# A decoder layer on 8 cores: most weights in plain fp32 in two column halves, instead of split in two parts

## The diff under test

Only k, v weights are still split. All others (q, gates, compression, output, gate, up, down) are multiplied as they were loaded, in plain fp32. The stationary operand is then 64 tokens wide, and the output is cut in two column halves: one goes to partitions 0 to 63 of a bank, the other to 64 to 127. The core's own tokens are kept in reversed order. The folds drop out, transposes take their place. Of k, v the two v of group A are computed token-major, so they need no transposing. Attention runs in 16 doubles (two heads' pairs at once, on the two halves of the partitions) with 3 score and value lags, among output units. Gate and up columns of one block share a unit. Places for loads are 10 at first and grow to 23 as tiles come free. `w_down` is read in two column passes. The biases take two loads instead of eight each, and are asked for behind the second of the last four k, v units; the compression weights are ordinary units.

```diff
-RING = 7
+RING = 10
+
+EXTRA = {"x3a": ("unit", LAST_KV), "x3b": ("unit", LAST_KV), "hi1": ("unit", LAST_KV), "kv_c": ("blocks", 1),
+         "x0a": ("unit", UNIT_AT["cmp", 1, 1]), "x0b": ("unit", UNIT_AT["cmp", 1, 1]),
+         "k_t": ("attend", LAST_W + 1), "x1a": ("attend", LAST_W + 1), "x1b": ("attend", LAST_W + 1),
+         "v_tok": ("attend", LAST_W + VALUE_LAG),
+         "x2a": ("attend", N_DOUBLES - 1 + TURN_LAG), "x2b": ("attend", N_DOUBLES - 1 + TURN_LAG),
+         "hi0": ("attend", N_DOUBLES - 1 + VALUE_LAG)}
+PLACES = list(range(RING)) + list(EXTRA)
...
+            for load in STREAM:
+                if load == BIAS_LOAD:
+                    sp.wait_ge(unit_done, done_at("kv", 2, 1))
+                    for r in range(2):
+                        sp.dma_start(bias[HEAD_DIM * r:HEAD_DIM * (r + 1), :, :], bass.AP(
+                            tab_dram, r * TAB, [[1, OWN], [2 * TAB, 8], [1, SEQ]])).then_inc(bias_in, 16)
...
-            def row_unit(w, dsts, lhs, first, last):
-                wh, wl = by_tile(w)
-                kt, n = unit_shape(w)
-                n = min(n, BANK)
-                for i in range(kt):
-                    for c, dst in enumerate(dsts):
-                        cs = slice(BANK * c, BANK * c + n)
-                        mm(dst, lhs(i), wh[:, i, cs], first and i == 0, False)
-                        done = mm(dst, lhs(i), wl[:, i, cs], False, last and i == kt - 1)
-                done.then_inc(unit_done, 1)
...
+            def ff_unit(w, b, u):
+                pe.wait_ge(*arrived(("w", w)))
+                if u == 0 and b >= 2:
+                    pe.wait_ge(rows_made, b - 1)
+                if b == 0:
+                    pe.wait_ge(x2_scaled, 1 + u // 4)
+                    if u == 0:
+                        pe.wait_ge(masked, N_DOUBLES)
+                for i in range(2):
+                    for h in range(2):
+                        done = mm(banks[ff_bank(b)][OWN * h:OWN * (h + 1), :], act2[:, u, i, :],
+                                  slot(("w", w))[:, HALF_D * i + BANK * h:HALF_D * i + BANK * (h + 1)],
+                                  u == 0 and i == 0, u == 7 and i == 1)
+                done.then_inc(unit_done, 1)
...
+    steps += [("gates", 0), ("q_turn", 0), ("compressed", 1), ("attend", 0)]
+    unit(*KV_UNITS[13])
...
+    order = list(range(8, 16))
+    for x in range(N_SWA, ATT_STEPS):
+        steps.append(("attend", x))
+        if x in (9, 11, 12, 13, 14, 15, 16, 17):
+            unit("out", order.pop(0))
+    for c in range(8):
+        unit("out", c)
```

More of the change, by code:

```diff
@@ L90 @@
 TAB = TAB_NSA + TAB_SWA
[L94 to L114, removed]
+DOUBLES = [("b", 0, p) for p in range(4)] + [(b, j, p) for b in "swc" for j in range(2) for p in range(2)]
+N_SWA = 4
+N_DOUBLES = len(DOUBLES)
+LAST_S = N_SWA + 3
+LAST_W = N_SWA + 7
+PROBS = 4
+TURN_LAG, VALUE_LAG, HEADS_LAG = 2, 3, 4
+ATT_STEPS = N_DOUBLES + HEADS_LAG
+VECS = [("g_ffn", KT), ("b_kv", 10), ("b_q", KT), ("pos", 2 * CMP_LEN), ("w2k", 2 * P), ("w2v", 2 * HEAD_DIM),
+        ("sink", 8), ("b_gate", N_GATES // 2)]
+CONSTS = [("ident", P), ("fold", P), ("ones", P), ("valid", 1), ("mask_k", SEQ), ("mask_c", N_CMP)]
 def columns(parts):
@@ L126, with unit @@
 CONST_AT, N_CONST = columns(CONSTS)
+KV_UNITS = [("kv", 0, part) for part in range(4)] + [("b", part) for part in range(2)] + \
+    [("kv", g, part) for g in (1, 2) for part in range(4)]
+PIECES = [range(0, 1), range(1, 2), range(2, 4)]
 def schedule():
     steps, units = [], []
-    def unit(*of, split=True):
+    def unit(*of):
         steps.append(("unit", len(units)))
         units.append(of)
[L139 to L206, removed]
@@ L219, in schedule, with kv, q @@
[L219 to L226, removed]
+    def kv(i, also=()):
+        unit(*KV_UNITS[i])
+        steps.extend(also)
+        if i + 2 < len(KV_UNITS):
+            steps.append(("split", i + 2))
+    def q(blk, parts):
+        for part in parts:
+            unit("q", blk, part)
+    steps += [("split", 0), ("split", 1)]
+    kv(0)
@@ new lines, in schedule @@
+    steps.append(("tables", 0))
+    kv(1)
+    kv(2)
+    steps.append(("spread", 0))
+    kv(3)
+    steps += [("kv_out", n) for n in range(4)] + [("turn_rstd", 0)]
+    kv(4)
+    kv(5)
+    steps += [("kv_out", 8), ("kv_out", 9)]
+    kv(6)
+    steps.append(("turn_vb", 0))
+    kv(7)
+    q(1, (0, 1))
+    kv(8)
+    q(1, (2, 3, 4))
+    kv(9)
+    q(1, (5, 6, 7))
+    steps += [("kv_out", n) for n in range(4, 8)] + [("q_scale", 1)]
+    kv(10, [("blocks", 0)])
+    steps.append(("q_turn", 1))
@@ new lines, in schedule @@
+    q(0, (0, 1, 2))
+    kv(11, [("blocks", 1)])
+    q(0, (3, 4, 5))
+    unit("cmp", 0, 0)
+    unit("cmp", 0, 1)
+    steps.append(("gelu", 0))
+    kv(12)
+    steps.append(("turn_hidden", 0))
+    unit("cmp", 1, 0)
+    unit("cmp", 1, 1)
+    steps += [("gelu", 1), ("compressed", 0)]
+    q(0, (6, 7))
+    steps += [("q_scale", 0), ("turn_hidden", 1)]
+    unit("gate")
+    steps += [("gates", 0), ("q_turn", 0), ("compressed", 1), ("attend", 0)]
+    unit(*KV_UNITS[13])
+    last_kv = steps.pop()[1]
@@ new lines, in schedule @@
+    for t in range(TT):
+        steps += [("v_tile", t)] + ([("attend", t + 1)] if t + 1 < N_SWA else [])
+    steps += [("v_out", t) for t in range(TT)]
+    order = list(range(8, 16))
[5 more added lines that the diff above has]
+        unit("out", c)
+    steps += [("x2", 0), ("x2", 1), ("x2_turn", 0), ("x2_turn", 1)]
+    for b in range(FF_BLOCKS):
+        for u in range(8):
+            unit("ff", b, u)
+            if b == 0 and u == 3:
+                steps.append(("x2_sum", 0))
+            if b and u == 1:
+                steps.append(("h", b - 1))
+        steps.append(("rows", b))
@@ L227 @@
+    for c in range(2):
+        for v in range(DOWN_UNITS):
+            unit("down", c, v)
+            if c == 0 and v == 1:
+                steps.append(("h", FF_BLOCKS - 1))
+            if c == 1 and v == 1:
+                steps.append(("y", 0))
+    steps += [("y", 1), ("final", 0)]
+    return steps, units, last_kv
+SCHEDULE, UNITS, LAST_KV = schedule()
 N_UNITS = len(UNITS)
 UNIT_AT = {of: w for w, of in enumerate(UNITS)}
-FIRST_FF = UNIT_AT["ff", 0, 0, 0]
-SHARED_UNITS = [w for w, of in enumerate(UNITS) if of[0] == "out" or FIRST_FF <= w < FIRST_FF + SHARED_FF]
@@ L249, in last_in_slot @@
[L249 to L270, removed]
@@ L273, with done_at @@
-SPLITS_AFTER = splits_after()
+KV_AT = [UNIT_AT[of] for of in KV_UNITS]
+STEP_AT = {step: n for n, step in enumerate(SCHEDULE)}
+STEP_AT["unit", LAST_KV] = STEP_AT["v_tile", TT - 1]
+def done_at(*of):
+    return UNIT_AT[of] + 1
 def stream():
@@ L286, in stream @@
             loads.append(("onehot", 0))
-    return loads[:-RING + 1] + [("g_final", 0)] + loads[-RING + 1:]
+        if of == ("down", 1, 0):
+            loads.append(("g_final", 0))
+    return loads
 STREAM = stream()
-STREAM_AT = {load: n for n, load in enumerate(STREAM)}
-BIAS_PLACE, X_PLACE, BLOCKS_PLACE, KV_C_PLACE, V_T_PLACE = range(RING, RING + 5)
-EXTRA = {("w", FIRST_FF + unit): place for unit, place in
-         ((0, BIAS_PLACE), (2, X_PLACE), (3, BLOCKS_PLACE), (5, KV_C_PLACE), (7, V_T_PLACE))}
@@ L298 @@
-RAW_SLOT, RAW_TURN, LAST_IN_RAW = {}, {}, {}
-filled = {i: [] for i in range(RING)}
-for load in STREAM:
-    at = EXTRA[load] if load in EXTRA else min(filled, key=lambda i: STREAM_AT[filled[i][-1]] if filled[i] else -1)
-    if load in EXTRA and at not in (X_PLACE, BLOCKS_PLACE):
-        before = []
-    else:
-        before = filled.setdefault(at, [])
-    RAW_SLOT[load], RAW_TURN[load], LAST_IN_RAW[load] = at, len(before) + 1, before[-1] if before else None
-    before.append(load)
+RING = 10
@@ new lines, with used_at, placed @@
+PLACES = list(range(RING)) + list(EXTRA)
+def used_at(load):
+    kind, n = load
+    if kind == "w":
+        return STEP_AT["unit", n]
+    return {"x": STEP_AT.get(("split", n), 0), "onehot": STEP_AT["tables", 0], "g_final": len(SCHEDULE)}[kind]
+def placed():
+    free = {at: -1 if at not in EXTRA else STEP_AT[EXTRA[at]] for at in PLACES}
+    place, turn, before, gate = {}, {}, {}, {}
+    count, held = dict.fromkeys(PLACES, 0), dict.fromkeys(PLACES)
+    for load in STREAM:
+        at = min(PLACES, key=lambda a: (free[a], PLACES.index(a)))
+        place[load], before[load], gate[load] = at, held[at], free[at]
+        count[at] += load not in (("x", 0), ("w", 0))
+        turn[load] = count[at]
+        held[at], free[at] = load, used_at(load)
+    return place, turn, before, gate
@@ L310, in bucket_of_distance, with first_load_behind @@
+PLACE, TURN, BEFORE, GATE = placed()
+def first_load_behind(step):
+    return next(load for load in STREAM if GATE[load] >= STEP_AT[step])
 def bucket_of_distance():
@@ new lines, in build @@
+        bias_c = sb("bias_c", [P, 8, N_CMP])
+        stat_min, stat_sum, factor = (sb(n, [P, 2 * N_DOUBLES]) for n in ("stat_min", "stat_sum", "factor"))
```

(186 more changed lines are left out.)

1354 lines of the change are left out of this document (538 added, 816 removed).

## The computation

```python
h = rms_norm(x, norm_mix)
proj = h @ w_in + b_in                 # q_a, 6 x (k or v) of 4 heads, gates, q_b, k_b, v_b
o_a = nsa_attention(...)               # 16 heads: compressed, selected and window branch, gated
o_b = swa_sink_attention(...)          # 16 heads: window of 128 with sinks
x = x + jnp.concatenate([o_a, o_b], axis=-1) @ w_out
h = rms_norm(x, norm_ffn)
x = x + (jax.nn.silu(h @ w_gate) * (h @ w_up)) @ w_down
return rms_norm(x, norm_final)
```

## Baseline

| | before |
|---|---|
| time, median of 3 | 827.3 us (822.86 to 829.64) |
| span of the profiled core | 815.3 us |
| TensorE busy | 658.9 us (81%) |
| VectorE busy | 520.2 us (64%) |
| ScalarE busy | 442.1 us (54%) |
| read from memory | 200.77 MB, 247 GB/s over the span |
| chain that ended last | PE 36%, DMA 33%, DVE 14%, ACT 7%, SPq 6% |

### Profiler output for the unedited kernel

The page is one execution under the profiler, slowest core; times in us unless marked ns, Lnnn a source line. Parts: engine busy times, 40 slices in busy tenths (PEclk is TensorE's granted clock), DMA queues, the critical chain, the costliest instruction groups (busy, mean ns, idle before and its releaser), DMA issues.

```text
span 815.3 us, 7260 instructions; the slowest of 8 cores (803.5 to 815.3 us)
## 1 busy us (share of the span) xinstructions
PE 658.9 (81%) x2752; PEld 502.3 (62%) x2752; DVE 520.2 (64%) x482; ACT 442.1 (54%) x447; POOL 72.8 (9%) x50
## 2 busy tenths in 40 slices
PE   3999999999730299999779999988878687777775
PEld 2777778789620145666558777767766566555563
DVE  3938444456700254555688998878778787777765
ACT  4824433533200335566768777766656667656653
POOL 0000000000300613323730000000000000000000
PEclk9999999999765557889978887877789998988887
DMA  8589656772118432459668999999999999999991
GB/s 257 186 252 291 191 162 193 217 213 79 48 50 270 158 118 103 147 180 325 227 198 277 337 342 343 345 331 339 348 338 339 335 344 342 341 333 345 318 312 28
DMA packets 30701, 201.81 MB, mean 248 GB/s; under 512 B 3291, under 2 KB 4315, under 8 KB 8332
## 3 DMA queue, kind: packets, MB, share of 16 engines
q1 hardware_dynamic: 30668, 201.36, 74.9%
HBM read 200.77 MB, written 0.58 MB: 247 GB/s over the span
## 4 chain that ended last, share of the span: by engine, by line
PE 36%; DMA 33%; DVE 14%; ACT 7%; SPq 6%; issue 3%; ACTq 0%; DVEq 0%
PE bank L1167 34%; DMA raw<-w_ff 14%; DMA raw_blocks<-w_down 11%; DVE w_lo L912 11%; ACT w_hi L698 5%; SPq L616 4%; DMA raw<-w_out 4%; DMA raw_x<-w_down 3%; PE bank L1316 2%; SPq L611 2%; DMA raw<-x_t 1%; ACT w_hi L696 0%; DVE up_rows L1121 0%; SPq L598 0%; DVE v_t L950 0%
## 5 line engine op out<-in xcount | busy, mean ns | idle before, releaser
L912 DVE TENSOR_TENSOR w_lo<-raw,w_hi 128x2048 fp32r<-128x2048 f32 (+3 forms) x148 | 314.3, 2142 | 212.3 <-ACT w_hi L698 127.7
L698 ACT ACTIVATE w_hi<-raw 128x2048 fp32r<-128x2048 f32 (+2 forms) x130 | 239.8, 1856 | 150.1 <-PE bank L1167 79.0
L1167 PE MATMUL bank<-w_hi,act 128*128 128x512 f32 x352 | 157.5, 447 | 32.3 <-DVE w_lo L912 26.6
L1167 PE MATMUL bank<-w_lo,act 128*128 128x512 f32 x352 | 153.2, 435 | 0.0
L1167 PEld LDWEIGHTS bank<-w_hi,act 128*128 128x128 f32 x352 | 77.2, 219 | 56.0 <-DVE w_lo L912 34.7
L1167 PE MATMUL bank<-w_hi,h_act 128*128 128x512 f32 x176 | 79.7, 453 | 28.4 <-DVE w_lo L912 28.4
L1167 PE MATMUL bank<-x_lo,w_hi 128*128 128x512 f32 (+1 forms) x224 | 86.2, 385 | 14.1 <-DVE w_lo L945 13.2
L1167 PEld LDWEIGHTS bank<-w_lo,act 128*128 128x128 f32 x352 | 77.1, 219 | 15.7 <-issue 0.3
L1167 PE MATMUL bank<-x_hi,w_lo 128*128 128x512 f32 (+1 forms) x224 | 85.5, 382 | 0.0
L1167 PE MATMUL bank<-x_hi,w_hi 128*128 128x512 f32 (+1 forms) x224 | 85.5, 382 | 0.0
L1167 PE MATMUL bank<-w_lo,h_act 128*128 128x512 f32 x176 | 77.5, 440 | 0.0
(11 more groups left out here) (184 smaller groups left out, 818.8 us busy)
## 6 DMA issues: line engine op xcount, KB each, us to landing
raw<-w_ff SPq DMA_DIRECT2D x65, 1024.0 KB, 19.6
raw<-w_down SPq DMA_DIRECT2D x34, 1024.0 KB, 23.5
raw<-w_q SPq DMA_DIRECT2D x16, 1024.0 KB, 7.4
raw<-w_out SPq DMA_DIRECT2D x16, 1024.0 KB, 9.2
raw<-w_kv SPq DMA_DIRECT2D x15, 768.0 KB, 10.8
raw_x<-w_ff SPq DMA_DIRECT2D x10, 1024.0 KB, 18.9
raw_blocks<-w_ff SPq DMA_DIRECT2D x10, 1024.0 KB, 19.8
raw_x<-w_down SPq DMA_DIRECT2D x5, 1024.0 KB, 23.3
```

The costliest lines, as they stand in the source:

```text
L698: nc.scalar.activation(hi, raw_unit[:, 0:hi.shape[1]], ACT.Copy).then_inc(hi_done, 1)
L912: nc.vector.tensor_tensor(lo[:, cols], slot(("w", w))[:, cols], hi[:, cols].bitcast(F32), ALU.subtract)\
L1167: return nc.tensor.matmul(dst, lhs, rhs, start=start, stop=stop, skip_group_check=True)
```

## On the chip

Run time went down by 17.5%.

The kernel after takes 683.46 us (median of 4, 682.02 to 703.84) beside 828.47 us for the kernel before on the same chip (median of 4, 822.86 to 836.59). In some executions the cores of one die are granted a lower clock and the time is some per cent longer (703.84 us here; 786.3 and 816.4 us of the first experiment), so the ratios leave such executions out. The ratio is 0.825, with a 95% interval of 0.820 to 0.831. The forecast was 695 us, in 668 to 745 us.

What follows compares the result with a forecast made beforehand. The front was taken as bound by TensorE, the feed-forward by loading. A feed-forward start near 340 us, 339 us of unit loads and an end of 13 us made about 692 us; predicted 695 us, 668 to 745 us.

Steps and rivals of the forecast that it cites:

- loading bounds the feed-forward, at 3.08 us a unit: Feed-forward: loading stays the limit at 340 GB/s, 110 of 132 units at 3.08 us each, 339 us.
- the two column halves run at once, so that plain fp32 stays under the load time: Feed-forward: a unit's products take 2.2 us, under 3.08 us; if one after the other, about 1,000 or 900 us.
- about 45 us go because the compression weights are loaded earlier and the biases are asked for earlier: Before attention: about 45 of the 49 us that TensorE waits for the compression are taken away.
- attention with the output projection needs 110 us: Attention with output projection, 279 to about 405 us before: 110 us in 16 doubles, feed-forward starts near 340 us.
- with 23 places 22 units are in when the feed-forward starts: Start of the feed-forward: about 22 of 132 units have landed, leaving 110 to load.
- the attention start: End of the front: about 205 us, 20 us of compression behind it, attention expected to start near 230 us.
- the end: After the feed-forward: the end stays as it is, at 13 us.
- the sum of 692 us: Whole kernel: 340 us to the feed-forward, 339 us of loading and 13 us of end.
- A fall to 0.81: Expectation for the run with both halves on the same partitions: up to 870 us if the granted clock falls to 0.81.

Runs made afterwards that it cites:

- the first experiment: Kernel after with both column halves of the gate, up and down units sent to partitions 0 to 63: 773.1 us profiled, 786.3 and 816.4 us otherwise.

## Afterwards

### Why the prediction was right

**The forecast: loading bounds the feed-forward, at 3.08 us a unit.** Right. In a window of 100 us in it both kernels load at 340 GB/s, although VectorE's busy time fell from 81 to 1 us. The whole stage went from 388.5 to 377.5 us only. Taking the splits of the gate, up and down weights away gained no more than those 11 us, and not through faster units.

**The forecast: the two column halves run at once, so that plain fp32 stays under the load time.** Right, and the change stands on it. The forecast had no row that showed it, so this was an assumption that came true. A unit takes 1.94 us. With both halves sent to the same output partitions a unit takes 3.48 us, TensorE is busy all the time and the kernel takes 773 us, 90 us more than the kernel after.

**The forecast: about 45 us go because the compression weights are loaded earlier and the biases are asked for earlier.** The size was near, the reason was wrong; this is the step that failed. The compression weights were not missing: the kernel before asked for all four units at 168.6 to 181.0 us, ahead of the biases, and each landed within 8.0 us. TensorE waited 48.9 us because ScalarE had to split a unit of the output weights before the last compression step, and that unit's load stood in the queue behind the biases. The 48 us in which the biases held the queue came from the form of their loads. Each source pattern began with a count of 2; while the eight larger loads ran, the share of the 16 loading engines was 0.13 (50 GB/s), as of 2 of them, and most held the one queue for 5.1 us, with all weights behind it. The kernel after loads the same rows by two loads that begin with 64 tokens: 1.25 us. In the kernel before, cutting each of those loads in two so that it begins with 64 tokens, with nothing else but the direction of the rows changed, took the time from 827.6 to 779.6 us. Turning the direction alone changed nothing (ratio 0.997). With the old form put into the kernel after, at its new, earlier place, the time rose to 722.7 us. So the earlier place did not cover the stall.

**The forecast: attention with the output projection needs 110 us.** Too long: 83.2 us. The forecast started from 126 us for this stage in the kernel before, up to 405 us; up to the first feed-forward product, at 414.5 us, it is 135.0 us. Part of the gain is the clock. Before, attention followed 33.6 us of idle TensorE and had a mean granted clock of 0.79; after it was 1.00. With the bias loads cut in the kernel before, TensorE's wait just before the first score fell from 48.9 to 2.5 us, the clock was 0.88 and the stage 123.7 us, so about 11 of the 52 us came with the loads (in a profile of another chip). The other 40 us came with the rewrite of this stage and the clock that it was granted. The kernel before multiplied the output units in two products for each block, split their weights in pieces among the steps and had one head pair at a time; after, TensorE is busy for 77.7 instead of 122.9 us. These parts were not run one by one, and how the 40 us divide is open.

**The forecast: with 23 places 22 units are in when the feed-forward starts.** Too many. Its 377.5 us at 337 GB/s are 127 MB, or 121 of 132 units: 11 were in. The kernel before had as many by the same count (388.5 us at 325 GB/s, 120 units). Seven of the 13 later places are first filled only after 258 us, near the end of attention, and attention was too short for their loads to land. With ten places all through the kernel takes 705.3 us, 22 us more (31 us by the ratios on the two chips), of which the longer feed-forward stage of its trace is 18 us; by their number the 13 others would be worth 40 us. This error (11 units, 34 us) and the two of the attention start (211 instead of 230 us) and its length (83 instead of 110 us), 46 us together, went against each other; the end was 4 us shorter than the 13 us given to it. That the sum of 692 us came so near 683 us is luck to this extent: two misses of some 40 us cancelled.

**The main cause.** The bytes are unchanged, and so is the rate where loading is the limit: about 201 MB at 340 GB/s are 590 us, and only the time in which loading stood still or ran thin could go. It went from about 225 to 90 us of the span, and the feed-forward starts at 294.0 instead of 414.5 us. The largest single piece that a run shows is the form of the bias loads: 48 of the 145 us when only they are cut in the kernel before, 39 to 48 us when the old form is put into the kernel after. From the bias loads behind the k, v units to the first score it is 84.3 us in the kernel before and 37.1 us with its loads cut, 41.2 us in the kernel after and 82.2 us with the old form in it.

By the two profiles, 135 us apart, 26 us are gained before these loads are asked for, partly since the last k, v unit now runs behind the first score; 43 us from there to the first score; 52 us in attention with the output projection; 11 us in the feed-forward and 4 us at the end. The later places, worth 18 to 31 us by a run, lie inside these stages: without them the feed-forward takes 395.4 us, longer than the 388.5 us of the kernel before. That the fp32 weights are no longer split gains nothing in the feed-forward by itself: it frees places and engines, and it does no harm only because the column halves run at once. What it gave in the 26 us of the front and in attention no run shows alone.

### What to carry to other kernels

Before giving an expected gain to the reordering of loads, read the DMA share of the stretch: a small steady fraction (here 0.13, as of 2 of 16) can point at the shape of one load and not at its place. Follow a wait back to the load that really came late: here it was not the one whose result was waited for, but one that an engine's list took first. Put a count that divides by 16, here 64, first in both patterns of a load. In a kernel that ends bound by loads, look for the time in which nothing is loaded; taking work from engines in the bound stage gains nothing, unless its buffers become places that fill before that stage.

### What the runs showed of the hardware

- Plain fp32 products of 64 output rows and 512 columns: 0.87 us each at a clock of 1.00 when one follows the other on the same output partitions (3.48 us for four), and four in 1.94 us when they alternate between partitions 0 to 63 and 64 to 127. Four on the same partitions but in four different banks took 4.43 us at 0.81.
- With both halves on the same partitions TensorE was busy for 100 of 100 us at a mean granted clock of 1.00; the split products of the kernel before, which fill all 128 rows, had a mean of 0.81 at 87.57 of 100 us. (1.00 is the level of 2.4 GHz, 0.50 that of 1.2 GHz; 0.81 is the mean that the profile gives for the window.) A fall to 0.81 had been allowed for here; it did not come. Filled rows and busy time alone do not settle the clock either: in the front of the kernel before, split products of 128 rows ran at 1.00 with TensorE busy for 99.09 of 100 us.
- A load of 256 KB whose pattern begins with 2 (DMA share 0.13) lets the queue go on only after 5.1 us, about as long as it takes to move it at 50 GB/s. The 2 MB in two loads that begin with 64 tokens hold it for 1.25 us and land in 8.0 and 13.3 us. The 16 loads of 128 KB hold it for 10.4 and 11.0 us.
